# Latent cache pages as 64 rows of two tokens, on one half of the partitions

## The diff under test

The host now lays a latent page out as 64 rows of two tokens (2 KB) where it was 128 rows of one token (1 KB). Of the two pages of a step and sequence, the first goes to partitions 0 to 63 and the second to 64 to 127; each partition's 2 KB hold the two tokens of a row. The columns of the transposed pages so come in another order (parity, page, row); the rotary keys are laid out by parity within a page, and the matmul that adds their part reads them, and writes its result, through a four-dimensional view in 64-column runs. Transposes, the weighted sum, waits and buffers are the same instructions as before.

```diff
-                        mm(o, q_rope_s[:, g, :], kr_t[e % 3], True, False)
+                        mm(o.rearrange("p (j a n) -> p j a n", j=2, a=2), q_rope_s[:, g, :],
+                           kr_t[e % 3].rearrange("p (a j n) -> p j a n", a=2, j=2), True, False)
...
-                            page(inp["cache_ckv"], pg, nat_c[e % 3][:, q, p, :], lat_in[e % 3])
+                            page(inp["cache_ckv"], pg, nat_c[e % 3][64 * p:64 * p + 64, q, :, :].rearrange("p k c -> p (k c)"), lat_in[e % 3])
...
-    a["cache_ckv"] = a["cache_ckv"][0]
-    a["cache_krope"] = a["cache_krope"][0].transpose(0, 2, 1)
+    a["cache_ckv"] = a["cache_ckv"][0].reshape(pool, PAGE // 2, 2 * KVL)
+    a["cache_krope"] = a["cache_krope"][0].reshape(pool, PAGE // 2, 2, ROPE).transpose(0, 3, 2, 1).reshape(pool, ROPE, PAGE)
```

## The program it belongs to

```python
def mla_logits(q_lat, q_rope, ckv, krope):
    s = jnp.einsum('bthc,bsc->bhts', q_lat, ckv) + jnp.einsum('bthr,bsr->bhts', q_rope, krope)
    return s.astype(jnp.float32) * MLA_SCALE

def mla_sample(q_lat, q_rope, c_kv, k_rope, w_uv, cache_ckv, cache_krope, layer, page_table):
    ckv_past = cache_ckv[layer, page_table].reshape(b, past, KV_LORA)      # 256 floats per token
    kr_past = cache_krope[layer, page_table].reshape(b, past, MLA_ROPE)    # 32 floats per token
    logits = jnp.concatenate(
        [mla_logits(q_lat, q_rope, ckv_past, kr_past),
         jnp.where(causal[None, None], mla_logits(q_lat, q_rope, c_kv, k_rope), -jnp.inf)], axis=-1)
    p = jax.nn.softmax(logits, axis=-1).astype(c_kv.dtype)
    o_lat = (jnp.einsum('bhts,bsc->bthc', p[..., :past], ckv_past)
             + jnp.einsum('bhts,bsc->bthc', p[..., past:], c_kv))
    return mla_out(o_lat, w_uv)
...
# channel mixer, for every token: 8 heads choose 16 of 16,384 experts each
act = jax.nn.gelu(jnp.einsum('chkd,cd->chk', u_emb[eid], xc), approximate=False)
return jnp.einsum('chk,chkd->cd', (gate * act.astype(jnp.float32)).astype(xc.dtype), v_emb[eid])
```

## Where the time went without the edit

| | |
|---|---|
| median of 3 runs | 999.68 us (998.39 to 1000.75) |
| the profiled execution | 999.13 us, span 997.3 us, mean granted TensorE clock 0.842 |
| busy share of the span | PE 73%, DVE 69%, POOL 61%, ACT 40% |
| DMA over the span | 377.54 MB in 122779 packets, mean 379 GB/s |
| DMA queues, share of 16 engines | q0 (gathers) 77.2%, q1 (ordinary loads) 20.0% |
| chain that ended last | DVE 27%, DMA 23%, PE 22%, POOL 15%, issue 7% |
| requests for latent pages | x64, 128 KB each, from 512.2 to 660.2 us |

### Profiler output for the unedited kernel

The page is one execution under the profiler, slowest core; times in us unless marked ns, Lnnn a source line. Parts: engine busy times, 40 slices in busy tenths (PEclk is TensorE's granted clock), DMA queues, the critical chain, the costliest instruction groups (busy, mean ns, idle before and its releaser), DMA issues.

```text
span 997.3 us, 13902 instructions
## 1 busy us (share of the span) xinstructions
PE 727.0 (73%) x4241; PEld 367.1 (37%) x4241; DVE 690.2 (69%) x1730; ACT 403.4 (40%) x1155; POOL 611.1 (61%) x593
## 2 busy tenths in 40 slices
PE   7999987765887878877559776876685576665444
PEld 3577545321444536644113322323132244221101
DVE  3633947988597653699978598999964355676542
ACT  1362233232666671333325434653456344142322
POOL 0100577767677776476776776767766465677670
PEclk9999999778999998998779997788677699886555
DMA  9953699999999999999999999999999999999996
GB/s 359 291 184 127 215 390 411 412 412 409 411 409 391 397 411 406 413 409 375 361 385 377 408 408 407 406 406 402 409 404 407 412 412 418 410 410 409 406 409 247
DMA packets 122779, 377.54 MB, mean 379 GB/s; under 512 B 16266, under 2 KB 40930, under 8 KB 118610
## 3 DMA queue, kind: packets, MB, share of 16 engines
q0 software_dynamic: 83568, 303.44, 77.2%
q1 hardware_dynamic: 38802, 73.00, 20.0%
q10 hardware_dynamic: 336, 0.22, 0.1%
HBM read 374.43 MB, written 2.50 MB: 378 GB/s over the span
## 4 chain that ended last, share of the span: by engine, by line
DVE 27%; DMA 23%; PE 22%; POOL 15%; issue 7%; SPq 3%; ACT 2%; POOLq 0%; ACTq 0%; DVEq 0%
PE bank L478 15%; DMA rows<-in_peer_v,eid 10%; POOL rows L2168 7%; DMA rows<-in_peer_u,eid 6%; PE acc L478 6%; DVE rows L1584 5%; POOL rows L2186 5%; DVE ql_t L1915 3%; DVE small L1914 2%; DMA first_u<-in_peer_u,eid 2%; SPq L2258 2%; DMA z<-in_cache_kv 2%; DMA x<-in_peer_u,eid 2%; PE bank L481 2%; DVE third_u L1584 1%
## 5 line engine op out<-in xcount | busy, mean ns | idle before, releaser
L478 PE MATMUL acc<-rows,spread 128*64 128x512 f32 (+1 forms) x1124 | 331.8, 710 | 141.9 <-DMA rows<-in_peer_v,eid 105.8
L2168 POOL DMA_INDIRECT rows<-in_peer_v,eid x254 | 267.0, 1051 | 125.3 <-issue 69.5
L2186 POOL DMA_INDIRECT rows<-in_peer_u,eid x162 | 174.3, 1076 | 68.7 <-issue 44.2
L478 PEld LDWEIGHTS acc<-rows,spread 128*64 128x64 f32 (+1 forms) x1124 | 84.3, 156 | 312.0 <-issue 233.3
L1584 DVE CUSTOM_DVE_ANT_0 rows<-rows,xr_even 128x1024 f32<-128x1024 f32 x89 | 108.3, 1218 | 47.5 <-DMA rows<-in_peer_u,eid 46.6
L1584 DVE CUSTOM_DVE_ANT_0 rows<-rows,xr_odd 128x1024 f32<-128x1024 f32 x73 | 89.3, 1223 | 27.2 <-DMA rows<-in_peer_u,eid 26.6
L1193 ACT ACTIVATE spread<-wide_consts,wts 128x64 f32<-128x64 f32 (+1 forms) x288 | 83.7, 337 | 4.7
L478 PE MATMUL acc<-more_v,spread 128*64 128x512 f32 (+1 forms) x140 | 68.5, 681 | 18.8 <-DMA rows<-in_peer_v,eid 12.3
L1184 ACT ACTIVATE gelus<-dots 128x2 f32<-128x2 f32 x144 | 28.6, 199 | 119.8 <-DVE dots L1584 119.3
L2186 POOL DMA_INDIRECT first_u<-in_peer_u,eid x33 | 34.2, 1036 | 62.8 <-DVE eid L2001 49.8
L1186 ACT ACTIVATE wts<-gelus,gate 128x1 f32<-128x1 f32 x288 | 69.1, 287 | 4.7
(11 more groups left out here) (295 smaller groups left out, 1273.0 us busy)
## 6 DMA issues: line engine op xcount, KB each, us to landing
wring<-in_w_pq SPq DMA_DIRECT2D x10, 1024.0 KB, 8.7
wring<-in_cache_ckv SPq DMA_DIRECT2D x40, 128.0 KB
rows<-in_w_in SPq DMA_DIRECT2D x2, 2048.0 KB, 14.7
wring<-in_w_pq SPq DMA_DIRECT2D x2, 2048.0 KB, 12.3
wring<-in_w_out SPq DMA_DIRECT2D x4, 1024.0 KB, 10.1
z<-in_w_pq SPq DMA_DIRECT2D x4, 1024.0 KB, 8.1
wring<-in_cache_kv SPq DMA_DIRECT2D x32, 128.0 KB, 16.0
rows<-in_peer_v,eid POOLq DMA_INDIRECT x254, 15.1
```

What stands on the lines that cost most here:

```text
L478: return T.matmul(o, lhsT=l, rhs=r, start=start, stop=stop, skip_group_check=True)
L2168: nc.gpsimd.indirect_dma_start(out=v_ring[V_PLACE[n]], out_offset=None, in_=inp["peer_v"], in_offset=bass.IndirectOffsetOnAxis(ap=eid[t][: ...
L2186: nc.gpsimd.indirect_dma_start(out=u_ring[U_PLACE[n]], out_offset=None, in_=inp["peer_u"], in_offset=bass.IndirectOffsetOnAxis(ap=eid[t][: ...
```

## Forecast, written ahead of the run

The prediction took full DMA engines to bound the latent stretch. Fewer packets would save 2.1 to 3.3 us, counted as 2 us because VectorE sets the pace in places: 999.7 - 2 = 997.7 us, range 993 to 1004 us.

## Measured

New time over old: 1.0251, so slower.

The kernel became slower: 1024.71 us (median of 6 runs, 1022.21 to 1026.99) against 998.69 us for the kernel before in the same session; the ratio is 1.0251 with a 95% interval of 1.0237 to 1.0266.

What follows compares the result with a forecast made beforehand.

Steps and rivals of the forecast that it cites:

- 4,096 packets less: On q1 in the latent stretch: 64 pages at 64 packets less, 33 to 53 us of engine time, 2.1 to 3.3 us on 16 engines.
- the DMA engines bound this stretch: From 540 to 662 us the DMA share is 1.04 at 406 GB/s; no other engine is busy all the time.
- the runner-up: VectorE, busy 106.28 of 122 us from 540 to 662 us, might take over as the limit and lose some gain.
- 8 to 13 ns for each packet: Estimated cost of a packet beyond its bytes, from a straight line through three rows of queue averages.
- averages over mixed packets: Mean times per packet by queue: latent stretch q1 37 ns, q0 144 ns; index stretch q1 30 ns, q0 157 ns.
- the sum itself: Same bytes in 4,096 fewer packets save 2.1 to 3.3 us; 2 us counted, 999.7 - 2 = 997.7 us.
- The slower way: Writing to half the partitions holds up gathers; 8% of the latent stretch adds some 9 us, 1009 us; slower's chance 0.24.

## Review

### Why the prediction was wrong

The forecast was 997.7 us, with a range of 993 to 1004: full DMA engines would have 4,096 packets less to move. The kernel took 1024.71 us. The main cause of the outcome is the place where the pages land, and not the size of their rows. With rows of 2 KB spread over all 128 partitions the kernel took 999.06 us, as before (ratio 0.9994, interval 0.9983 to 1.0005); with the old rows of 1 KB on one half it took 1022.68 us, 2.2% more than before. Over the stretch in which pages go to one half, a 4 KB gather packet (one row of an expert table) takes 188 ns on average instead of 163.

The size of the loss follows from these packets, as a sum of their times on 16 engines against the kernel before. From 512 to 690 us of the changed kernel 12,644 gather packets at 24.7 ns more are 19.5 us. The 4,096 page packets at 107.5 ns, against twice as many at 46.3 ns, are 3.8 us more, and 2,341 rows of 512 B at 5.6 ns more are 0.8 us. That makes 24.1 us; the two profiled executions differ by 27.9 us and the medians by 26.0. The rest is not accounted for packet by packet, but over the whole execution the time of all packets of the two queues, on 16 engines, grew from 968.5 to 994.9 us, by 26.4 us. The loss reaches the end nearly whole, since the DMA engines are full (a share of 1.02 to 1.04) from before this stretch until shortly before the end: once the rate is back the gathers have no spare rate to catch up with.

Point by point:

- That the DMA engines bound this stretch was right, and it is why the loss showed in full. VectorE, the runner-up with 106 of 122 us from 540 to 662 us, fell to 88 us in the same window of the changed kernel (columns: PE, PEld, DVE, ACT, POOL, granted clock, DMA share, GB/s):

```profile
540.00:662.00 122.00, 82.05 (x436) 33.44 (x435) 87.56 (x133) 47.01 (x131) 73.00 (x70) 0.83 1.04 351
```

It waited for gathered u rows: 23.8 us in all in this window, where it had waited 6.6. The largest of these waits (us in total, times, longest), first in the kernel before, then in the changed one:

```profile
DVE rows L1584 <- DMA rows<-in_peer_u,eid: 6.3, 5, 2.1
```

```profile
DVE rows L1585 <- DMA rows<-in_peer_u,eid: 14.8, 8, 3.1
```

- That 4,096 packets less save 2.1 to 3.3 us was too much. A 2 KB packet on all partitions took 86.4 ns and two 1 KB packets took 2 x 46.3 ns; the difference of 6.2 ns per pair is 1.6 us over 16 engines. With the 2 KB rows on all partitions the kernel took 0.8 us less than the kernel before in its session, and its interval includes no change. The forecast's 8 to 13 ns for each packet came from a line through averages over mixed packets; one through the 1 KB and 4 KB packets of the kernel before (46.3 and 163.1 ns) gives 7.4 ns.
- The step that failed is the sum itself, which counted packets and bytes and took the partitions to which they go as free of cost. "The change moves the same bytes in fewer packets" left out the part of the diff that decided the outcome: 24.7 ns more for each gather packet, 19.5 us in all.
- The slower way, that writing to half the partitions holds up the gathers, was named, but it was given a chance of 0.24 and a price of 9 us, from the stretch ahead of the latent one, in which the pages of the index cache arrive, at 374 GB/s, 8% less. Its direction was right and its price was 2.9 times too small (26.0 us were lost). The working was a little low (8% of the whole latent stretch of 150 us is 12 us), and the loss was larger than 8%: the changed stretch ran at 348 GB/s against 401, 13% less, over 175 us. Index pages carried 2.82 of 25.03 MB, and the latent ones with their rotary keys carry 6.27 of 42.16 MB; that this share sets the size is not shown.
- The trace of the kernel before had a plainer sign of it than the averages over mixed packets that the prediction used (157 ns against 144). The index pages too land on 64 adjacent partitions each. From 445 to 512 us, while they arrive, a 4 KB gather packet takes 175 ns on average, where it takes 163 in the latent stretch. So the same loss may lie in the index stretch of both kernels: an estimate from 5,409 gather packets at 12 ns more, on 16 engines, is 4 us. This is not shown, since the index rows are also short (512 B) and no run spread them.

The page "SBUF — State Buffer" of the Trainium skill, section "Door 1: The DMA port swizzle", says that partitions 0 to 63 reach 8 of the 16 DMA ports and 64 to 127 the other 8. All runs here agree: half the ports for a page, slower; 64 rows on every second partition, which by that map meet all 16 ports, not slower. The same page of the Trainium skill, section "Can I just issue two DMAs to hit both halves?", says that this doesn't help, and the runs agree there too: pages alternating between the halves lost 25.1 parts in a thousand, four of one half in a row 24.1. The page "DMA: Bandwidth & Descriptors" of the Trainium skill, section "Back-pressure in remote DMA", says of transfers between cores that stalled writes also stall the other queues of the engine that sends them. The slower gathers beside the pages (188 ns instead of 163) would fit that, but no run here shows that it holds for loads from HBM. The records here don't name the engine or the port of a packet, so that the ports are the mechanism is argued from that map; that one half is the cause is shown.

### What to carry to other kernels

Where DMA engines are full, ask of a new layout not only how many packets it makes but on which partitions each single transfer lands: here pages onto one half slowed the gathers under way beside them by 15% (188 ns instead of 163), and the order in which the halves took turns changed nothing. If longer rows leave fewer rows than partitions, spread them (every second partition) and let the reading order follow; here that cost nothing. Compare the duration of one packet of each size in the trace before counting packets: here one of 2 KB took 86.4 ns and two of 1 KB took 92.6, so merging them was worth little.

### What the runs showed of the hardware that was not expected

- Sending each page to one half took 13% off the rate of all traffic, though only a seventh of it was on the pages' queue: 6.27 of 42.16 MB were q1's from 540 to 660 us, and the stretch fell from 401 to 348 GB/s. The lowest slice shows 313 GB/s. In the eight slices of 403 to 412 GB/s only two page packets start.
- The median packet on full engines took 27 ns for 512 B, 46 ns for 1 KB, 84 ns for 2 KB and 159 ns for 4 KB, while the pages were spread over all partitions (the 2 KB figure from the run with 2 KB rows on every second partition, the others from the kernel before).
- The issue of a page on SyncE became longer with fewer rows: 366 ns for 128 rows of 1 KB, 496 ns for 64 rows of 2 KB on a half and 502 ns on every second partition. It was off the path in the run that lost nothing.
